# Streaming encoder step: gate chain beside the input projection, a second load of the tokens, new orders in the seams and in the prompt attention

**Profiler page.** One profiled execution on the slowest core, in us unless ns is written; L12 is line 12 of the kernel. 1 busy time (PEld: TensorE's weight loads), 2 busy tenths in 40 slices (PEclk: granted clock), 3 DMA queues, 4 the chain that ended last, 5 costly groups with the idle time before them and its releaser, 6 DMA issues. The chain is left out here.

```text
span 3546.5 us, 45943 instructions
## 1 busy us (share of the span) xinstructions
PE 3209.0 (90%) x18420; PEld 2800.8 (79%) x18420; DVE 1239.5 (35%) x2002; ACT 630.9 (18%) x1290; POOL 1071.9 (30%) x525
## 2 busy tenths in 40 slices
PE   7998497588999999997999958997778999999999
PEld 6887375378999999996888847775467999999998
DVE  3000432753332233335505136663344232323323
ACT  3111222121000000002111115553312000000000
POOL 4340111442233332335355300000162332234330
PEclk9999555799999999999999979998989999999999
DMA  4221221421111111111222115326640111111111
GB/s 145 95 87 38 66 72 45 154 77 36 36 36 59 47 35 35 35 48 36 86 96 94 63 39 167 96 78 207 234 145 28 36 48 35 35 45 49 47 35 54
DMA packets 196299, 257.77 MB, mean 73 GB/s; under 512 B 35684, under 2 KB 132968, under 8 KB 196168
## 3 DMA queue, kind: packets, MB, share of 16 engines
q1 hardware_dynamic: 154936, 195.07, 17.5%
q10 hardware_dynamic: 40464, 59.81, 4.9%
q0 software_dynamic: 768, 1.05, 0.1%
HBM read 205.78 MB, written 50.65 MB: 72 GB/s over the span
## 5 line engine op out<-in xcount | busy, mean ns | idle before, releaser
L61 POOL TENSOR_TENSOR A_weights<-A_raw,g_one 128x1024 fp32r<-128x1024 f32 (+1 forms) x95 | 206.6, 2175 | 573.6 <-PE A_bank L951 323.4
L925 PE MATMUL A_bank<-A_xth,A_weights 128*128 128x384 f32 x1056 | 353.7, 335 | 0.0
L925 PE MATMUL B_bank<-B_xth,B_weights 128*128 128x384 f32 x1056 | 353.6, 335 | 0.0
L926 PE MATMUL A_bank<-A_xth,A_weights 128*128 128x384 f32 x1056 | 353.4, 335 | 0.0
L927 PE MATMUL A_bank<-A_xtl,A_weights 128*128 128x384 f32 x1056 | 353.3, 335 | 0.0
L927 PE MATMUL B_bank<-B_xtl,B_weights 128*128 128x384 f32 x1056 | 353.2, 335 | 0.0
L926 PE MATMUL B_bank<-B_xth,B_weights 128*128 128x384 f32 x1056 | 353.2, 334 | 0.0
L61 POOL TENSOR_TENSOR B_weights<-B_raw,g_one 128x1024 fp32r<-128x1024 f32 (+1 forms) x63 | 143.8, 2282 | 589.2 <-PE B_bank L951 323.4
L697 PE MATMUL A_bank<-A_weights,A_xth 128*128 128x512 f32 x720 | 283.4, 394 | 0.3 <-POOL A_weights L644 0.3
L698 PE MATMUL A_bank<-A_weights,A_xth 128*128 128x512 f32 x720 | 281.3, 391 | 0.0
L699 PE MATMUL A_bank<-A_weights,A_xtl 128*128 128x512 f32 x720 | 281.2, 391 | 0.0
(11 more groups left out here) (414 smaller groups left out, 6059.7 us busy)
## 6 DMA issues: line engine op xcount, KB each, us to landing
A_raw<-in_w_gu_dram SPq DMA_DIRECT2D x21, 1024.0 KB, 5.3
B_raw<-in_w_gu_dram SPq DMA_DIRECT2D x21, 1024.0 KB, 7.4
frun_v<-in_cache_v_dram SPq DMA_DIRECT2D x8, 2048.0 KB, 10.3
B_run_k<-in_cache_k_dram SPq DMA_DIRECT2D x7, 2048.0 KB, 9.6
qkvo<-w_in_hidden ACTq DMA_DIRECT2D x54, 256.0 KB, 2.0
w_in_raw<-in_w_in_a_dram SPq DMA_DIRECT2D x24, 512.0 KB, 3.6
A_raw<-in_w_down_dram SPq DMA_DIRECT2D x11, 1024.0 KB, 4.9
B_raw<-in_w_down_dram SPq DMA_DIRECT2D x11, 1024.0 KB
```

Source lines behind the costliest of these rows:

```text
L61: return pool.tensor_tensor(out, in_, ones, ALU.mult)
L925: pe.matmul(out, h[:, f, k], xth[:, k, thirds[j]], start=(k == 0), stop=False)
L926: pe.matmul(out, l[:, f, k], xth[:, k, thirds[j]], start=False, stop=False)
```

**Starting point.**

| | us |
|---|---|
| median of 3 runs | 3558.92 (3557.43 to 3563.28) |
| the profiled execution, own time | 3547.93 |
| its span in the profile | 3546.5 |
| PE busy | 3209.0 (90%) |
| mean granted clock of PE | 0.937 |
| one tile of w_in, 24 matmuls | 5.44 |
| mask matmuls of the prompt attention (L2029), 256 | 22.6 busy |
| w_in, with the gate products | 3 to 345 |
| mgates | 345 to 395 |
| mprompt, mrun | 395 to 660 |
| A3 | 660 to 2079 |
| fgates, fprompt, frun | 2083 to 2570 |
| B2 | 2584 to 3546 |

**Reference program.**

```python
q, k, v, o, ig, fg = jnp.split(xn @ w_in, ...)            # the input projection, 8 + 8 gate columns last
li = gate_chunks(soft_cap(ig + b_i))                      # soft_cap(z) = 15 * tanh(z / 15)
lf = gate_chunks(jax.nn.log_sigmoid(soft_cap(fg + b_f)))
b = jnp.cumsum(lf, axis=-1); m_t = ...                    # running maximum, then exp(...) factors for each token
...
x = x + mixer(rms_norm(x)); x = x + swiglu(rms_norm(x))   # in each layer
...
s = einsum(q, k) * B_HD ** -0.5 + cum_q - cum_k           # forgetting attention, 16 heads, query blocks of 128
p = softmax(where(q_pos >= k_pos, s, -inf)); out = p @ v
```

**Modification.** Five things change.

1. The gate products are made after column block 1 instead of after block 5 (`g_after`), with their weights loaded and split in between the blocks' own. The gate chain runs inside the projection (`MlstmGates`, called `aside`): its ScalarE steps stand behind the evictions of certain tiles, its transposes and small matmuls ahead of tiles 1 and 3 of block 4, its DVE steps at the end of the projection's DVE list. Its rows lie in `g.x`, which is overwritten, and the two gate halves move to the same partitions by a DMA on chip. Of the stage mgates only eight GpSimd instructions stay (`mlstm_masks`).
2. Since `g.x` is overwritten, SyncE loads the 9 token tiles a second time in mprompt, behind the last chunk's load.
3. In the lin-to-ffn seams DVE runs `low(t-3)` ahead of the wait for tile t, the last three tiles' `low`, `make`, `root` and `high` are reordered, the transposes of the last two tiles move from the first to the second third of the first gate products, and the split of the first down weights waits for the last `make`.
4. In the to_last seam ACT scales the tile instead of DVE, `high` and `low` come one tile earlier, and `make` stands ahead of `low`.
5. `fox_prompt` takes the query blocks from 7 down to 0. The causal mask is added by GpSimd to one 128 x 128 block of the forget values for each unit and head, and the four mask matmuls are gone. `shift` waits for that addition, and the addition waits for the `shift` of the block before with the same head. `IN_STEPS` become (3, 4, 5, 6). Column blocks with another place in the banks are now 2, 1 and 0.

```diff
+    def scale(self, act, t):
+
+        if not 0 <= t < NT or self.gain is not None:
+            return
+        act.wait_ge(self.inverted, t + 1)
+        if t >= self.SLOTS:
+            act.wait_ge(self.transposed, 2 * (t - self.SLOTS) + 2)
+        act.activation(self.tok[:, t % self.SLOTS, :], self.g.x[:, t, :], ACT.Copy, scale=self.rms[:, t:t + 1]).then_inc(self.tile_made, 1)
 
...
+        if self.gain is None:
+            return
         if t >= self.SLOTS:
             dve.wait_ge(self.transposed, 2 * (t - self.SLOTS) + 2)
-        if self.gain is None:
-            dve.tensor_scalar(tile, x, rms, None, ALU.mult).then_inc(self.tile_made, 1)
-            return
...
+                if self.gates and b == self.g_after:
+                    sp.dma_start(self.g_raw, self.wvs[0][:, :, self.g_col:self.g_col + self.g_n]).then_inc(self.g_loaded, 16)
...
+                if self.gates and b == self.g_after:
+                    split_gates()
+                    if self.aside:
+                        self.aside.gpsimd(pool)
...
+                if self.gates and b == self.g_after:
+                    gate_products()
...
+                    if self.gates and (b0 + bl, t) == (self.g_after + 1, 0):
+                        copy_gates()
+                    if self.aside:
+                        self.aside.scalar(act, b0 + bl, t)
...
+                    if mode == "residual" and par == 1:
+                        follow.low(dve, t - 3)
...
                         if par == 1:
-                            follow.low(dve, t - 3)
                             follow.make(dve, t - 1)
...
+            follow.low(dve, NT - 3)
             follow.make(dve, NT - 1)
-            for t in range(NT - 3, NT):
+            for t in range(NT - 2, NT):
                 follow.low(dve, t)
...
                 pool.wait_ge(before.psum_ready, 2 * NT)
+                pool.wait_ge(self.xt.tile_made, NT)
...
-                    if making and j == 0 and k in (2, 5):
-                        xt.transpose(pe, NT - 2 + k // 3)
+                    if making and j == 1 and k in (0, 5):
+                        xt.transpose(pe, NT - 2 + k // 5)
...
             for t in range(NT):
-                follow.high(act, t - 4)
                 follow.root(act, t - 1)
                 follow.square(act, t, (self.added, (G - 1) * NY + 2 * t + 2))
-            follow.high(act, NT - 4)
+                follow.scale(act, t - 1)
+                follow.high(act, t - 3)
             follow.root(act, NT - 1)
+            follow.scale(act, NT - 1)
             for t in range(NT - 3, NT):
                 follow.high(act, t)
...
                 if last and follow:
-                    follow.low(dve, t - 4)
                     follow.make(dve, t - 1)
+                    follow.low(dve, t - 3)
...
-        bi, bf, bi15, bf15 = (s.sb(n, [A_H, 1]) for n in ("bi", "bf", "bi15", "bf15"))
-        m0, mprev, bend, gend = s.sb("m0", [A_H, DEC_BATCH]), s.sb("mprev", [A_H, NG]), s.sb("bend", [A_H, NG]), s.sb("gend", [A_H, NG])
-        diag, gcs = s.sb("diag", [A_H, A_H, DEC_BATCH]), s.sb("gcs", [DEC_BATCH, A_H])
-        loaded = s.sem("loaded")
...
+    def scalar(self, act, b, t):
+        if (b, t) == self.COPIED_AT:
+            act.wait_ge(self.lin.g_copied, 3)
+            act.dma_start(self.lf, self.logits[A_H:2 * A_H, :]).then_inc(self.moved, 16)
+        if (b, t) == self.CAPPED_AT:
+            act.wait_ge(self.scaled, 2)
+            act.activation(self.li, self.li, ACT.Tanh, bias=self.bi15[:, :], scale=1.0 / CAP).then_inc(self.tanh_done, 1)
+            act.wait_ge(self.moved, 16)
+            act.activation(self.lf, self.lf, ACT.Tanh, bias=self.bf15[:, :], scale=1.0 / CAP).then_inc(self.tanh_done, 1)
+        if (b, t) == self.EXP_AT:
+            act.wait_ge(self.abs_done, 1)
+            act.activation(self.u, self.u, ACT.Exp, scale=-1.0).then_inc(self.exp_done, 1)
+        if (b, t) == self.LOG_AT:
+            act.wait_ge(self.sum_done, 1)
+            act.activation(self.lw, self.w, ACT.Ln).then_inc(self.ln_done, 1)
+        if (b, t) == self.FACTORS_AT:
+            act.wait_ge(self.arg_done, 3)
+            act.activation(self.gg, self.gg, ACT.Exp).then_inc(self.exps_done, 1)
+            act.activation(self.ws, self.ws, ACT.Exp).then_inc(self.exps_done, 1)
+            act.activation(self.en, self.m, ACT.Exp, scale=-1.0).then_inc(self.exps_done, 1)
...
+    def tensor(self, pe, b, t):
+        g, gend, small = self.g, self.gend, self.small
+        if (b, t) == self.TURNED_AT:
+            pe.wait_ge(self.A_done, 1)
+            pe.wait_ge(self.exps_done, 3)
+            for n in range(NT):
+                for kind, row in ((KIND_A, self.A), (KIND_G, self.gg), (KIND_W, self.ws), (KIND_E, self.en)):
+                    ins = pe.transpose(self.tp[:, n, kind, :], row[:, n * P:(n + 1) * P], g.ident[0:A_H, 0:A_H])
+            ins.then_inc(self.turned, 1)
+        if (b, t) == self.SPREAD_AT:
+            pe.wait_ge(self.gend_done, 1)
+            pe.wait_ge(self.made, 3)
+            for j in range(A_PAIRS):
+                pe.matmul(small[:, j * NP:(j + 1) * NP], self.pair_sel[:, j].rearrange("k e d -> k (e d)"), gend[:, 0:NP], start=True, stop=True)
+            pe.matmul(small[:, 64:128], self.ones8[:, :], self.diag[:, :, :].rearrange("k h c -> k (h c)"), start=True, stop=True)
+            pe.transpose(small[0:DEC_BATCH, 128:128 + A_H], gend[:, NP:self.NG], g.ident[0:A_H, 0:A_H]).then_inc(self.turned, 1)
...
                 if not running:
+                    wait(sp, rounded, 5)
+                    for t in range(NT):
+                        sp.dma_start(g.x[:, t, :], g.x_tile(t)).then_inc(g.x_back, 16)
...
                     wait(sp, final_s, 16 * (A_PAIRS + 1))
+                    wait(sp, g.x_back, 16 * NT)
...
-    IN_STEPS = (1, 2, 3, 5)
+    IN_STEPS = (3, 4, 5, 6)
...
+                def mask(j, i):
+
+                    if i == ORDER[0]:
+                        pool.wait_ge(nc_loaded[j % SLOTS], j // SLOTS * 32 + 32)
+                    for e in range(2):
+                        cols = ncum[:, j % SLOTS, e, i * P:(i + 1) * P]
+                        if i != ORDER[0]:
+                            pool.wait_ge(shifted, 2 * unit_of(j, i) - 1 + e)
+                        pool.tensor_tensor(cols, cols, corner[:, :], ALU.add).then_inc(masked, 1)
...
+                        nj, ni = next_unit(j, n)
+                        if nj < PAIRS:
+                            mask(nj, ni)
+                        if n % HALF == HALF - 1:
+                            scale_gate(j, n // HALF)
...
-                    emptied = unit(j, i) - (1 if 0 < i < HALF else 0)
+                    emptied = unit_of(j, i) - (1 if i < HALF - 1 else 0)
...
                                 es = rows_of(e)
-                                pe.matmul(ps[e][:, base + a:base + b], q[es, slot, qs], k[es, slot, a:b], start=first, stop=(q is ql and b < width))
-                    for h in range(2):
-                        for e in range(2):
-                            es = rows_of(e)
-                            ins = pe.matmul(ps[e][:, base + width - P:base + width], halves_r[es, h, :], corner_r[es, h, :], start=False, stop=(h == 1))
+                                ins = pe.matmul(ps[e][:, base + a:base + b], q[es, slot, qs], k[es, slot, a:b], start=first, stop=(q is ql))
                     ins.then_inc(scores_ready, 1)
...
+                            dve.wait_ge(turned, at["prob", fj, ORDER[fn], last, tiles[0]][0])
+                    dve.wait_ge(masked, 2 * u + e + 1)
```

More of the change, by code:

```diff
@@ L591, in each_segment @@
             if when(mode):
-                run(engine, blocks // 2, lambda i: body(n, i, b0), chain)
+                for i in range(blocks // 2):
+                    body(n, i, b0)
             b0 += blocks
@@ L669, in tensor, with gate_products @@
             pe.wait_ge(*banks_free)
+        def gate_products():
+            gh, gl = self.gh, self.gl
+            pe.wait_ge(self.g_split, 4)
+            for j in range(3):
+                xs = slice(j * THIRD, (j + 1) * THIRD)
+                out = self.g_psum[j][:, 0:THIRD]
+                for k in range(KC):
+                    pe.matmul(out, gh[:, k], xth[:, k, xs], start=(k == 0), stop=False)
+                    pe.matmul(out, gl[:, k], xth[:, k, xs], start=False, stop=False)
+                    ins = pe.matmul(out, gh[:, k], xtl[:, k, xs], start=False, stop=(k == KC - 1))
+                ins.then_inc(self.g_ready, 1)
         def products(n, i, b0):
@@ L726, in scalar, with copy_gates @@
             xt.high(act, 1)
+        def copy_gates():
+            for j in range(3):
+                act.wait_ge(self.g_ready, j + 1)
+                act.activation(self.g_out[:, j * THIRD:(j + 1) * THIRD], self.g_psum[j][0:self.g_n, 0:THIRD], ACT.Copy).then_inc(self.g_copied, 1)
         def evacuate(n, i, b0):
@@ L766, in scalar @@
             act.wait_ge(self.stored[k], self.nb * (NT // BANKS) * 16)
```

(47 more changed lines are left out.)

507 lines of the change are left out of this document (245 added, 262 removed).

**After the run.** Faster: a run takes 2.4% less time than it did.

The kernel after took 3471.8 us (median of 4, 3469.6 to 3472.7), the kernel before 3558.2 in the same group: a ratio of 0.976 (95% interval 0.974 to 0.977), 86 us less. The forecast was 3471 and 88 us less. The two agree better than the working deserves: executions of one kernel spread over 45 us here, on the granted clock of one stage, and two terms of the sum were off in opposite directions.

The account below looks back on a forecast made before the run. PE was taken as the bound, busy 3209.0 of 3546.5 us, so time comes from its needless work, waits or lower clock. Savings of 38.6 + 35 + 1 + 13 = 88 us from 3547.9, plus 11.0, gave 3471; range 3425 to 3500.

Parts of the forecast that it names:

- Part 1: Gate chain moved beside the input projection: 38.6 us saved of the 66.15 between last block product and mixer, between 36 and 42.
- Part 2: Second load of the token tiles in the prompt mixer: zero cost, bounds zero and +10 us.
- the transfer: Nine 512 KB tile loads in the prompt mixer: some 24 us, from 10.3 us for a 2048 KB load.
- Part 3: Both lin-to-ffn seams: 17.5 us saved for each, from PE waits and slow clock, 35 in all, 30 to 37.
- Part 4: The to_last seam: a ring through two engines as long as the period, so 1 us saved; bounds 8 saved, 4 lost.
- Part 5: Prompt attention with new block order and masks on GpSimd: 13 us saved, bounds 28 saved and 8 lost.
- the price of the four mask matmuls: Prompt attention: four mask matmuls delay the next instruction by 0.27 us; 64 units make 18.6 us, 2.3 for each pair.
- The order: Prompt attention, blocks 7 to 0: a 1.7 us wait at the pair change raises idle time from 2.3 to about 3.5.
- entry and end: Prompt attention: 3 us gained at entry without `corner_r`, 3 lost on the largest first unit, 3 gained on the smallest last.
- rival (d): Prompt attention falls to 1.2 GHz after longer idle at pair changes, about 30 us for each pair, slower overall; chance 0.03.
- The conversion: From profiled execution to median: 3460 us plus the 11.0 by which before's median stood above its profiled execution gives 3471.
- Rival (c): The prompt mixer keeps the full clock, saving up to 48 us in its 96 us window: 3423; chance 0.07.

Follow-up runs that it names:

- e1: The kernel before, unchanged, profiled once more: 3548.7 us, median of 10 (3532.3 to 3560.0).
- after again: The kernel after, unchanged, run again on another chip: 3441.6 us, median of 4 (3428.8 to 3459.4), ratio 0.969.
- e7: The kernel before with only the lin-to-ffn seam changes, but GpSimd's first down split not waiting for the last make: 3518.4 us, one execution.
- e10: The kernel after with SyncE issuing the running states' loads and 24 extra transposes at the mixer's start: 3428.8 us (3407.4 to 3468.0), ratio 0.965.

**Why the forecast was right, and where it wasn't.**

**Part 1: 38.6 forecast, 39.2 measured.** The terms: gate products 12.5 as in the forecast (61.5 us from block 1 to block 2, 49.0 for a block); transposes and small matmuls 4.0 for 5 (block 4 took 53.0); exit, masks and leaving 8.6 for 10.0. That makes 41.0; the projection's own start was 1.7 us longer in after's profile, as in e1's, and after again has it without that.

**Part 2: zero, and zero.** The mixers of after and its variants lie on the same line as those of before. The step that was mis-sized is the transfer, 24 us, which took about 17, from the first issue to the last landing. The row behind it, 10.3 us for 2048 KB, isn't of a load alone: in that stage other loads of 2048 KB and smaller ones go beside it, and in windows of 30 us the core's DMAs move 262 to 321 GB/s in before.

**Part 3: 35 forecast, 39 measured.** The waits of 16.2 are right. The rest is worth 3.3 for each seam instead of 1.3. Behind the last wait in before's second seam PE worked 3.8 us at 1.2 GHz, as the window shows, and in after the clock doesn't fall there: 1.9 of the 3.3. The other 1.4 isn't traced.

```profile
2717.43:2721.20 3.77, 3.77 (x15) 3.77 (x16) 1.84 (x3) 1.19 (x2) 0.00 (x0) 0.50 1.03 351
```

That `make` was held up by the split is right, and e7 prices it.

**Part 4: 1 and 0.** Right.

**Part 5: 13 forecast, 3.3 (after) and 7.2 (after again) measured.** This is the part that failed, in two steps; pairs take 34.0 where the forecast names 33.4. The first is the price of the four mask matmuls, 0.27 for each unit by the earlier trace rows. They were followed by another kind of work, and that change has a price of its own. In before the mask's matmuls start 0.17 after the last scores, the first line here; in after again the last scores of the same shape are followed by the transposes 0.27 after they start (timelines):

```profile
2261.26 0.34 PE L2025 MATMUL fprompt_scores<-fprompt_kh,fprompt_ql 64*128 64x384 f32 x2
```
```profile
2211.20 0.34 PE L2128 MATMUL fprompt_scores<-fprompt_kl,fprompt_qh 64*128 64x384 f32 x2
2211.38 0.34 PE L2128 MATMUL fprompt_scores<-fprompt_kh,fprompt_ql 64*128 64x384 f32 x2
2211.65 0.55 PE L2145 MATMUL fprompt_turn<-g_ident,fprompt_gp 128*128 128x128 f32 x3
```

So 0.17 + 0.27 became 0.27: 0.17 saved for each unit, 1.4 for a pair instead of 2.3, and 1.17 measured. The order cost 0.60 instead of 1.2, though its wait of 1.7 is there to the hundredth; the ascending order had small waits of its own that went. Net 0.57 for 1.15, half, 4.6 us in all for 9.2 to 10; entry and end gave nearly the 3 that were forecast (7.2 less 4.6). The second is the clock: rival (d) came in small. After waits at the change of pairs PE fell to 1.2 GHz for 3.4 us, four times in after's profile, not at all in after again: 2.9 of the 3.8 us between the two; the other 0.9 is the later rise at the stage's start. With no fall 7.2 are left, so the price of the masks is the larger miss.

**The conversion.** "The median stands 11.0 above the profiled execution" was true and not a constant. In before's profile PE worked 16.8 us at full clock in the mixer; 0.68 of that is 11.4. In after's it was 6.8 us, 4.6. With the mixers brought to the low clock before stands at 3559.3 and e1 at 3532.3 + 23.2 = 3555.5, after at 3477.3 and after again at 3459.4 + 13.7 = 3473.1: 78 to 86 us apart. The forecast of 88 is thus 2 to 10 too high, and 3471.8 against 3471 is luck beyond that: on another chip the same kernel has a median of 3441.6.

**Rival (c)**, a mixer at full clock, had the right size and the wrong form: not all or nothing but a share of 3 to 61 us in each profiled execution. I had taken one execution's pattern for the kernel's. The Trainium skill (TensorE: Matmul & The Clock Gate, Part 1) has sustained activity release the throttle. The attention agrees (busy 30.68 of 34.01 us at 1.00); the mixer's 16.90 of 16.90 us at 0.50 in e10 does not. What in its work keeps the clock down, and what lifts it in some executions, stays open. That the chain beside the projection raises the share is not shown either: 24 executions of kernels with it lie on average some 20 us under their slowest, 56 without it 14, with a scatter of 11 to 16.

**What to carry to other kernels.**

Where one stage's clock differs from execution to execution, compare kernels stage by stage, and profile the old kernel twice before you read anything from the difference. A serial chain on few partitions is nearly free beside a long run of products (here 4.0 us of PE's time for a wait of 45), if its steps are placed where the engines are idle anyway. Price a few removed matmuls not by the start of what follows them, but by that less the hop which the following work pays in any case.

**What was new about the hardware.**

A small instruction of VectorE with two inputs from on-chip memory can last as long as the GpSimd instruction beside it. The gate chain's scans over 16 elements took 0.24 us each in before. In after seven of eight took 1.8 to 2.4, beside GpSimd's splits, and the last, with GpSimd through, 0.24. First before's group, then after's scans (smallest, middle and largest ns of one), then one of them and the split beside it:

```profile
L1235 DVE TENSOR_TENSOR_SCAN mgates_m<-mgates_lf,mgates_m,mgates_li 8x16 f32<-8x16 f32 x8 | 1.9, 240 | 0.3
```
```profile
L1287 DVE TENSOR_TENSOR_SCAN g_x<-g_x,w_in_m x8: 239/2010/2445, 201.5 to 216.7; 8x16 f32<-8x16 f32 x8
```
```profile
205.56 2.44 DVE L1287 TENSOR_TENSOR_SCAN g_x<-g_x,w_in_m 8x16 f32<-8x16 f32 x1
```
```profile
205.56 2.40 POOL L673 TENSOR_TENSOR w_in_weights<-w_in_raw,w_in_weights 128x1024 fp32r<-128x1024 f32 x1
```

The split kept its 2.40. `make` in the old seam fits the same reading: GpSimd's 5.36 us end at 2715.60, and `make` ends 1.09 later, near its own 1.28; in e7 the split ends at 2694.11 and `make` again 1.09 later. It also goes the other way. A scan over 1024 elements on VectorE held up the split that began under it, 4.25 us instead of 2.40; the scan ends at 201.44, the split 2.19 later:

```profile
197.64 3.80 DVE L1284 TENSOR_TENSOR_SCAN g_x<-g_x 8x1024 f32<-8x1024 f32 x1
```
```profile
199.38 4.25 POOL L673 TENSOR_TENSOR w_in_weights<-w_in_raw,w_in_weights 128x1024 fp32r<-128x1024 f32 x1
```

So in these rows the two take turns by whole instructions, and what a small one loses is what is left of the other's. This is the shared interface that the Trainium skill (GPSIMD Engine Reference, Key points) names for instructions with two inputs from on-chip memory. The `shift`s kept their 1.22 us beside the masks. And nine loads of 512 KB in flight together moved at about 400 GB/s for 14 us, one store of the mixer counted in, where the forecast had counted 200, from a load that had others beside it.
